# Decoder block on eight cores: x, B, gated products, probabilities, attention outputs and the prefix's normed rows turned by transposing transfers instead of TensorE, scores folded to 128 keys

### What is the reference?

```python
u = rmsnorm(h, g_mix[i])
proj = u @ w_in[i]
q, k, v, z, xbc, dt_raw, g_a, g_s = jnp.split(proj, offsets, axis=-1)
...
# attention: query block of 128 against the block before and its own
qi = jnp.arange(ATTN_BLOCK)[:, None] + ATTN_BLOCK
kj = jnp.arange(2 * ATTN_BLOCK)[None, :]
dist = qi - kj
valid = (dist >= 0)[None] & (dist < WINDOW)[None] & (key_pos >= 0)
scores = jnp.where(valid[None, :, None, None], scores, -jnp.inf)
m = jnp.maximum(scores.max(axis=-1), sink)
e = jnp.exp(scores - m[..., None])
probs = e / (e.sum(axis=-1) + jnp.exp(sink - m))[..., None]
out = jnp.einsum('bnhgqk,bnkhd->bnqhgd', probs, vw)
out_a = attn @ w_attn_br[i]
...
# scan: conv, silu, then per chunk and group
xbc = jax.nn.silu(causal_depthwise_conv(xbc, conv_w[i], conv_b[i]))
cb = jnp.einsum('bclgn,bcsgn->bcgls', cc, bc)
y_diag = jnp.einsum('bcgels,bcsgep->bclgep', cb[:, :, :, None] * decay, xd)
states = jnp.einsum('bclgn,bcgel,bclgep->bcgepn', bc, decay_states, xd)
y = (y_diag + y_off + d_skip * xh)
y = rmsnorm(y * jax.nn.silu(z), g_ssd[i], SSM_NORM_EPS)
out_s = y @ w_ssd_br[i]
merged = jax.nn.sigmoid(g_a) * out_a + jax.nn.sigmoid(g_s) * out_s
# then w_o, a SwiGLU feed-forward, the per-layer embedding gate, a final norm
```

### What does the change do?

TensorE's transposes are taken out (those of the core's own rows at the start stay) and the same tiles are turned by `dma_start_transpose`, all issued by the sync engine: per prefix chunk x (four 128x128 blocks) and B (one), per scan chunk the same and the gated product (four), per attention unit the probabilities (four), per query block the attention outputs (eight), per prefix row tile sixteen. The turned tiles land in SBUF, so the copies out of PSUM go too. XBX and XBX_p are laid out chunk by chunk, so that one transfer reads one row of 512. The scores are not masked by matmuls (but for the first query block): VectorE writes the block before's score over the own block's where k > q (`copy_predicated`), the exponentials then run over 128 keys instead of 256, and GpSimd parts the turned probabilities into the two blocks again with two `affine_select`.

```diff
--- before.py
+++ after.py
@@ -605,8 +615,11 @@
 
                     bk = claim(acc, key, by)
                     for k in range(nk):
-                        ins = e.matmul(out=bk[:, 0:MW], lhsT=wb[:, k, cb * 128:(cb + 1) * 128],
-                                       rhs=src[:, k, tg * MW:(tg + 1) * MW], start=(k == 0), stop=(k == nk - 1))
+                        if src is XBX:
+                            out, rhs = bk[:, 0:MW].rearrange("p (c l) -> p c l", c=4), XBX[:, k // 4, tg * 4:(tg + 1) * 4, k % 4 * 128:(k % 4 + 1) * 128]
+                        else:
+                            out, rhs = bk[:, 0:MW], src[:, k, tg * MW:(tg + 1) * MW]
+                        ins = e.matmul(out=out, lhsT=wb[:, k, cb * 128:(cb + 1) * 128], rhs=rhs, start=(k == 0), stop=(k == nk - 1))
                     ins.then_inc(s_acc, 1)
 
                 def early_proj(key, by, wb, cb, src, a, b):
...
@@ -685,23 +703,12 @@
                             bk = claim(paux, (nm, r), "dve")
                             e.matmul(out=bk[:, 0:NP4], lhsT=CS("fold")[32 * r:32 * (r + 1), :], rhs=tab[32 * r:32 * (r + 1), :], start=True, stop=True).then_inc(s_paux, 1)
 
-                def s1_tokens(s):
-
-                    g, c = s // NT, s % NT
-                    cs = slice(c * 128, (c + 1) * 128)
-                    if c == 0:
-                        e.wait_ge(s_silu, SILU_OF[g])
-                    bk = claim(paux, ("s1", s), "dve").bitcast(BF16)
-                    for i in range(4):
-                        e.transpose(out=bk[:, i * 128:(i + 1) * 128], in_=XBX_p[g % 2][:, i, cs], identity=identb)
-                    e.transpose(out=bk[:, 512:640], in_=XBB_p[:, g % 2, cs], identity=identb).then_inc(s_paux, 1)
-
                 def s1_state(s):
 
                     g, c = s // NT, s % NT
                     bk = claim(stb, ("s1", g), "dve") if c == 0 else stb.bank(("s1", g))
-                    e.wait_ge(s_paux_dve, paux.freed(("s1", s)))
-                    e.matmul(out=bk[:, 0:512], lhsT=Btok_p[s % 2], rhs=xw_p[s % 2], start=(c == 0), stop=(c == NT - 1)).then_inc(s_s1, 1)
+                    e.wait_ge(s_xwp, s + 1)
+                    e.matmul(out=bk[:, 0:512], lhsT=xtk[s % 2][:, 4, :], rhs=xw_p[s % 2], start=(c == 0), stop=(c == NT - 1)).then_inc(s_s1, 1)
 
                 def scores(n):
 
...
@@ -709,44 +716,27 @@
                     if n == 0:
                         e.wait_ge(s_rope, len(ROPE))
                     bk = claim(prb, ("sc", n), "act")
-                    for hh in range(2):
-                        e.matmul(out=bk[:, hh * 512:(hh + 1) * 512], lhsT=identb, rhs=bc(maskb[0 if j else 1].unsqueeze(1), [128, 2, 256]), start=True, stop=False)
+                    if j == 0:
+                        for hh in range(2):
+                            e.matmul(out=bk[:, hh * 512:(hh + 1) * 512], lhsT=identb, rhs=bc(maskb[1].unsqueeze(1), [128, 2, 256]), start=True, stop=False)
                     for i in range(2):
                         for hh in range(2):
                             hs = slice(hh * 64, (hh + 1) * 64)
                             ins = e.matmul(out=bk[:, hh * 512 + i * 256:hh * 512 + (i + 1) * 256], lhsT=QT[hs, b * 4 + hp * 2 + i, j * 128:(j + 1) * 128],
-                                           rhs=KT[hs, b, j * 128:j * 128 + 256], start=False, stop=(i == 1))
+                                           rhs=KT[hs, b, j * 128:j * 128 + 256], start=(j > 0), stop=(j > 0 or i == 1))
                     ins.then_inc(s_pair, 1)
-
-                def probs_turned(n):
-
-                    e.wait_ge(s_ex, n + 1)
-                    bk = claim(paux, ("pt", n), "act").bitcast(BF16)
-                    for kb in range(2):
-                        for i in range(4):
-                            ins = e.transpose(out=bk[:, (kb * 4 + i) * 128:(kb * 4 + i + 1) * 128], in_=attE[n % 2][:, i, kb * 128:(kb + 1) * 128], identity=identb)
-                    ins.then_inc(s_paux, 1)
 
                 def values(n):
 
                     j, u = n // 4, n % 4
                     if n == 0:
                         e.wait_ge(s_vone, 1)
-                    e.wait_ge(s_paux_act, paux.freed(("pt", n)))
+                    e.wait_ge(s_pm, 2 * n + 2)
                     bk = claim(paux, ("pv", n), "dve")
                     for i in range(4):
                         for kb in range(2):
                             ins = e.matmul(out=bk[:, i * 65:(i + 1) * 65], lhsT=attP[n % 2][:, kb * 4 + i, :], rhs=Vt[:, j + kb, u // 2 * 2 + i // 2, :], start=(kb == 0), stop=(kb == 1))
                     ins.then_inc(s_paux, 1)
-
-                def outputs_turned(j):
-
-                    e.wait_ge(s_paux_dve, paux.freed(("pv", 4 * j + 3)))
-                    bk = claim(paux, ("at", j), "act").bitcast(BF16)
-                    for f in range(8):
-                        ins = e.transpose(out=bk[:, f * 128:(f + 1) * 128], in_=attO[:, f * 128:(f + 1) * 128], identity=identb)
-                    ins.then_inc(s_paux, 1)
-
 
                 def exponents(i):
 
...
@@ -758,14 +748,11 @@
                         ins = e.matmul(out=bk[:, c * 128:(c + 1) * 128], lhsT=arep[:, c, :], rhs=C("tri"), start=True, stop=True)
                     ins.then_inc(s_lrp, 1)
 
-                def x_tokens(n):
+                def c_by_b(n):
 
                     g, cs = n // NT, slice(n % NT * 128, (n % NT + 1) * 128)
                     bk = claim(xb, ("x", n), "dve")
-                    for i in range(4):
-                        e.transpose(out=bk.bitcast(BF16)[:, i * 128:(i + 1) * 128], in_=XBX[:, 4 * g + i, cs], identity=identb)
-                    e.transpose(out=bk.bitcast(BF16)[:, 512:640], in_=XBB[:, g, cs], identity=identb)
-                    e.matmul(out=bk[:, 320:448], lhsT=XBB[:, g, cs], rhs=XBB[:, 4 + g, cs], start=True, stop=True).then_inc(s_x, 1)
+                    e.matmul(out=bk[:, 0:128], lhsT=XBB[:, g, cs], rhs=XBB[:, 4 + g, cs], start=True, stop=True).then_inc(s_x, 1)
 
                 def decays(n):
 
...
@@ -820,22 +807,12 @@
                         o = bk[:, i * 128:(i + 1) * 128]
                         if i % 2 == 0:
                             e.wait_ge(s_mt, 2 * n + i // 2 + 1)
-                        e.matmul(out=o, lhsT=XBX[:, 4 * g + i, cs], rhs=dgh[g % 2][:, i, :], start=True, stop=False)
-                        e.matmul(out=o, lhsT=XBX[:, 4 * g + i, cs], rhs=dgl[g % 2][:, i, :], start=False, stop=False)
+                        e.matmul(out=o, lhsT=XBX[:, g, n % NT, i * 128:(i + 1) * 128], rhs=dgh[g % 2][:, i, :], start=True, stop=False)
+                        e.matmul(out=o, lhsT=XBX[:, g, n % NT, i * 128:(i + 1) * 128], rhs=dgl[g % 2][:, i, :], start=False, stop=False)
                         for hh in range(2):
                             h = 2 * i + hh
                             ins = e.matmul(out=o[:, hh * 64:(hh + 1) * 64], lhsT=MT[h // 4][:, h % 4, :], rhs=xd[n % 2][:, h * 64:(h + 1) * 64], start=False, stop=(hh == 1))
                     ins.then_inc(s_yd, 1)
-
-                def v_turned(n):
-
-                    e.wait_ge(s_vg, n + 1)
-                    if n == 0:
-                        e.wait_ge(s_z_dve, zb.freed(("z", 1)))
-                    bk = claim(vtb, ("vt", n), "act").bitcast(BF16)
-                    for i in range(4):
-                        ins = e.transpose(out=bk[:, i * 128:(i + 1) * 128], in_=vg[n % 2][:, i * 128:(i + 1) * 128], identity=identb)
-                    ins.then_inc(s_vt, 1)
 
                 gmix_spread()
                 e.wait_ge(s_cstb, 1)
...
@@ -1052,12 +1026,77 @@
                 for i in range(1, NJ):
                     if i >= NX:
                         e.wait_ge(s_u, i - NX + 1)
+                        if i - NX >= NT:
+                            turn_rows(i - NX)
                     load_rows(i)
+                for i in range(max(NT, NJ - NX), NJ):
+                    e.wait_ge(s_u, i + 1)
+                    turn_rows(i)
+
+                def turn_prefix(n):
+
+                    g, cs = n // NT, slice(n % NT * 128, (n % NT + 1) * 128)
+                    if n % NT == 0:
+                        e.wait_ge(s_silu, SILU_OF[g])
+                    if n >= 2:
+                        e.wait_ge(s_s1, n - 1)
+                    e.dma_start_transpose(out=xtk[n % 2][:, 0:4, :], in_=XBX_p[g % 2][:, n % NT, :]).then_inc(s_xt[n % 2], 16)
+                    e.dma_start_transpose(out=xtk[n % 2][:, 4:5, :], in_=XBB_p[:, g % 2, cs]).then_inc(s_xt[n % 2], 16)
+
+                def turn_probs(n):
+
+                    e.wait_ge(s_ex, n + 1)
+                    if n >= 2:
+                        e.wait_ge(s_paux, paux.filled(("pv", n - 2)))
+                    e.dma_start_transpose(out=attP[n % 2][:, 0:4, :], in_=attE[n % 2].rearrange("p i k -> p (i k)")).then_inc(s_pt[n % 2], 16)
+
+                def turn_outputs(j):
+
+                    e.wait_ge(s_paux_dve, paux.freed(("pv", 4 * j + 3)))
```

(140 more changed lines are left out.)

85 lines of the change are left out of this document (39 added, 46 removed).

### What did one profiled run look like?

How to read it: one execution, slowest core, us unless ns; L and a number is a source line. 1 busy time by engine, 2 the same in 40 slices (tenths; PEclk the granted TensorE clock), 3 DMA queues, 4 the chain that set the end, 5 groups by cost and what they waited for, 6 DMA issues and landing times.

```text
span 2307.3 us, 34028 instructions; the slowest of 8 cores (2304.6 to 2307.5 us)
## 1 busy us (share of the span) xinstructions
PE 2240.4 (97%) x12118; PEld 1066.3 (46%) x12118; DVE 1029.4 (45%) x1558; ACT 657.7 (29%) x1126; POOL 576.3 (25%) x630
## 2 busy tenths in 40 slices
PE   6999999999999999999999999999999999999996
PEld 3544445444555444444444444444444444444443
DVE  5558887887997111121232422322312312315535
ACT  5447555766777101101112000000000000002433
POOL 0220000111776111111143122021021121124665
PEclk9999999999999999999999999999999999999998
DMA  9653152433121544344484364444433344364503
GB/s 236 166 92 65 29 92 40 74 56 64 32 54 29 101 77 79 66 81 83 92 205 78 65 118 73 75 80 83 74 73 73 74 78 88 73 110 73 92 10 137
DMA packets 33797, 192.60 MB, mean 83 GB/s; under 512 B 3681, under 2 KB 5089, under 8 KB 13665
## 3 DMA queue, kind: packets, MB, share of 16 engines
q0 software_dynamic: 23360, 154.94, 37.9%
q1 hardware_dynamic: 9554, 34.18, 4.4%
q10 hardware_dynamic: 720, 1.31, 0.2%
HBM read 336.96 MB, written 8.39 MB: 150 GB/s over the span
## 4 chain that ended last, share of the span: by engine, by line
PE 89%; DVE 5%; ACT 2%; issue 2%; POOL 0%; DMA 0%; DVEq 0%; SPq 0%; ACTq 0%; POOLq 0%
PE pb L608 53%; PE pb L616 13%; PE pb L1007 13%; PE pb L795 2%; ACT arena L1134 1%; DVE arena L1421 1%; DVE arena L1548 1%; PE pair L713 1%; PE pb L653 1%; DVE arena L1564 1%; PE pb L1030 1%; DVE arena L1456 1%; PE pb L727 0%; PE pair L717 0%; PE pair L672 0%
## 5 line engine op out<-in xcount | busy, mean ns | idle before, releaser
L608 PE MATMUL pb<-arena 128*128 128x512 bf16 x5632 | 1222.8, 379 | 1.1 <-DVE arena L1554 0.7
L608 PEld LDWEIGHTS pb<-arena 128*128 128x128 bf16 x5632 | 550.8, 98 | 667.0 <-issue 4.6
L616 PE MATMUL pb<-arena 128*128 128x512 bf16 (+1 forms) x1760 | 391.6, 376 | 0.0
L1007 PE MATMUL pb<-arena 128*128 128x512 bf16 x1408 | 305.2, 379 | 0.3 <-DVE arena L1745 0.3
L1342 ACT ACTIVATE arena<-pb 128x512 f32<-128x512 f32 x88 | 52.3, 597 | 781.6 <-DVE pb L1724 781.6
L616 PEld LDWEIGHTS pb<-arena 128*128 128x128 bf16 x1760 | 165.4, 98 | 187.0 <-issue 4.4
L1707 DVE TENSOR_TENSOR arena<-pb,arena 128x512 f32<-128x512 f32 x224 | 154.8, 691 | 217.0 <-PE pb L1007 144.7
L1007 PEld LDWEIGHTS pb<-arena 128*128 128x128 bf16 x1408 | 137.7, 98 | 166.9 <-issue 1.3
L1724 DVE TENSOR_TENSOR pb<-pb,arena 128x512 f32<-128x512 f32 x120 | 83.9, 700 | 284.1 <-PE pb L608 270.0
L1456 DVE SCALAR_TENSOR_TENSOR arena<-arena 128x1024 f32<-128x1024 f32 x132 | 172.5, 1307 | 15.6 <-ACT arena L1118 9.8
L1745 DVE TENSOR_TENSOR arena<-pb,arena 128x512 bf16<-128x512 f32 x88 | 60.9, 692 | 244.7 <-PE pb L608 244.7
(11 more groups left out here) (222 smaller groups left out, 1921.3 us busy)
## 6 DMA issues: line engine op xcount, KB each, us to landing
arena<-w_in POOLq DMA_DIRECT2D x52, 1024.0 KB, 9.9
arena<-w_gate POOLq DMA_DIRECT2D x22, 1024.0 KB, 9.1
arena<-w_up POOLq DMA_DIRECT2D x22, 1024.0 KB, 9.1
arena<-w_down POOLq DMA_DIRECT2D x20, 1024.0 KB, 9.1
arena<-xr SPq DMA_DIRECT2D x8, 1024.0 KB, 12.8
arena<-xpr SPq DMA_DIRECT2D x8, 1024.0 KB, 12.7
arena<-w_ssd_br POOLq DMA_DIRECT2D x8, 1024.0 KB, 9.0
arena<-w_o POOLq DMA_DIRECT2D x8, 1024.0 KB, 13.7
```

The lines of the kernel that those rows point to most:

```text
L608: ins = e.matmul(out=bk[:, 0:MW], lhsT=wb[:, k, cb * 128:(cb + 1) * 128], rhs=src[:, k, tg * MW:(tg + 1) * MW], start=(k == 0), stop=(k == ...
L616: ins = e.matmul(out=bk[:, 0:b - a], lhsT=wb[:, k, cb * 128:(cb + 1) * 128], rhs=src[:, k, a:b], start=(k == 0), stop=(k == KC - 1))
L1007: ins = e.matmul(out=bk[:, 0:MW], lhsT=wdn[cp][0][:, k, cb * 128:(cb + 1) * 128], rhs=ACTT[:, ring + k, tg * MW:(tg + 1) * MW], start=(k = ...
```

### How fast was the old version?

| | |
|---|---|
| Median of 3 runs | 2311.37 us (2310.42 to 2311.93) |
| Profiled execution, its own time | 2309.83 us |
| Its span, slowest core (all cores) | 2307.5 us (2304.6 to 2307.5) |
| TensorE matmul busy | 2240.4 us, 97% |
| VectorE, ScalarE, GpSimd busy | 1029.4, 657.7, 576.3 us |
| Granted TensorE clock, mean | 0.996 |
| Transfers of gss (sync queue, 256 KB each) | 3.4 us from issue to landing |
| Scan stage (first to last z matmul and its tail) | about 556 to 750 us |

### What was predicted before the run?

TensorE was taken to bound the touched part, narrowly, until VectorE becomes the limit. The start, two convolution windows and scan gave -9 -40 -9 -2, about -60 us: likeliest 2252 us, range 2215 to 2325.

### Did it help?

Slower: a run takes 5.8% more time than it did.

The changed kernel takes 2446.34 us against 2311.65 us: a ratio of 1.0578 (95% interval 1.0562 to 1.0594), about 134 us slower. In some executions one or both dies ran slower, in this kernel as in the others (up to 2785 us); the two medians include such executions, the ratio and the undisturbed ranges (2440.11 to 2449.49 against 2310.42 to 2311.93 us) do not.

What follows compares the result with a forecast made beforehand.

Steps and rivals of the forecast that it cites:

- The count of removed work: On TensorE: 896 transposes (69 to 88 us) and 56 of 64 mask matmuls (17 us) go, 86 to 105 us together.
- the forecast's parts by window: TensorE time removed: 9 us before 110 us, about 60 from 110 to 450, 14 to 556, 20 to 30 in the scan.
- slower a chance of 19%: Transposing transfers take some 10 us to land; each scan chunk waits 3 us (+95 us), prefix products too; about 2345 us; 0.19.
- the scan 2 us shorter: Scan, 556 to 750 us: of 20 to 30 us TensorE time removed, little is gained, -2 us.
- The queue closes a loop: Scan: x is sent only after the gated product (644.7 us), needed at about 648; 3.4 us left, gain probably eaten by waits.
- the way from issue to landing at 3.4 us: Scan: landing time taken from the sync queue's 256 KB transfers, set against the 3.4 us left for x.
- VectorE would only lose small copies: VectorE loses only small copies, about 10 us from 110 to 450 us and 7 us in the scan.
- -9 us forecast: Start, before 110 us: 9 us of TensorE time removed makes it 9 us shorter.
- -40 and -9 us forecast: From 110 to 450 us, 340 us become about 300; from 450 to 556 us, 106 become about 97.

### Why was the prediction wrong?

The forecast was 2252 us (2215 to 2325); the kernel took 2446 us. The count of removed work was right: 952 TensorE instructions fewer, by their times in the trace before worth 86 to 105 us (the forecast's parts by window add up to a little more, 103 to 113, which decided nothing). The prices of what replaced them were wrong: in every stretch the transfers were priced at nothing or at the gain alone. The forecast had given slower a chance of 19%, at 2345 us, if a transposing transfer took some 10 us to land and held up every chunk of the scan by 3 us. The direction came true, that mechanism only in part: the median transfer landed after 2.5 us, and only 37 of 208, all of them with a 1 MB load under way beside them, took over 6 us, up to 43 us.

**The main cause is the scan, 258.3 us instead of 186.4 (in the medians of the cores 257.0 instead of 185.8), by two effects of one step: x is now turned by a transfer into SBUF.** The forecast had the scan 2 us shorter.

*The queue closes a loop.* The forecast saw it: x for a later chunk is sent only after the gated product, and there were 3.4 us to spare. It priced the way from issue to landing at 3.4 us, from 256 KB plain transfers, and booked only the loss of the gain. What it left out is the queue's own time and the weight loads. Each transposing transfer holds the sync queue for 1.2 us in the median, whether it turns four 128x128 blocks (1.17 to 1.19) or one (1.20), and three stand in a row: the timeline of one chunk has 5.8 us from the end of the gated product to the start of x's products. And a transfer of x that meets two weight loads lands after up to 15.6 us instead of 2.7. Of VectorE's 59.0 us of waits for x and B 32.8 us are three waits behind such loads, the other 26.2 us nineteen of 0.5 to 2.7 us. With nothing changed but the order, x ahead of an older chunk's gated product, the waits fell to 11.6 us and the scan to 231.8 us. That is 26.5 us, for both kinds of wait together; no run took them apart.

*VectorE's products of x became slow.* The forecast said that VectorE would only lose small copies. But its two products per chunk, which read x from PSUM and the factor from SBUF in a steady 0.68 us, now read both from SBUF and take 0.68 to 1.76 us, median 1.47 (1.69 with the loop open, when 61 of 64 meet an instruction of GpSimd and not 53). With TensorE turning x into PSUM once more and all transfers kept, they took 0.68 again and the scan 201.5 us: another 30.3 us. In the timeline a pair that took 2.36 us lies beside a product of GpSimd of 1.67 us, which takes 1.27 us at other times. The Trainium skill, SBUF — State Buffer, section "Who interferes with whom", says that a VectorE instruction with two SBUF inputs contends with a GpSimd instruction that reads SBUF, and one with at most one SBUF input, outside its 2-port modes, does not. By that rule this product alone changes class in the scan, and the 0.68 and 1.47 us agree. The trace agrees too: the 102 products of the eight cores that had no GpSimd instruction beside them took 0.68 to 0.69 us from SBUF, and the 137 that had one all the way 1.75 in the median. No run took GpSimd's work away, and one product that lay wholly beside a GpSimd product took 0.69 us, so which of its instructions count stays open.

What the 15 us are by which 201.5 exceeds 186.4 was not tested. VectorE still waited 20.3 us for the transfers there, in five waits, of which the longest three (7.4, 7.0 and 3.5 us) follow weight loads; TensorE's mean granted clock was 0.94 instead of 0.99.

**The start: -9 us forecast, +29.5 measured.** Only the 9 us of transposes were in the sum; eight transfers of 512 KB close to a time when the DMA engines are already 79% busy (the first 110 us of the kernel before) were taken as free. From 100 to 145 us the hardware queue moved 0.87 MB in packets that took 85.3% of the engines' time, VectorE stood 33.9 us in one wait, and a 1 MB weight load beside them took 40.5 us instead of 11.8. With the rows alone back on TensorE the stretch was 149.2 us again. The slowest core shows the most of it: in the medians of the eight cores the start grew by 18.1 us, and 17.3 of them came back.

**The convolution: -40 and -9 us forecast, +25.1 measured.** Its first 340 us were to become about 300, with VectorE as the next limit. VectorE's busy time did not fall by the 10 us of its copies, it rose by 10 (338.8 us of 433, before 328.8 of 407), and it waited 42.7 us for turned prefix tiles and TensorE 43.2 us behind it. With prefix x and B alone back on TensorE the stretch took 409.4 us (-23.2). Of the 42.7 us, 34.5 are six waits for tiles that were being turned beside a 1 MB weight load. These transfers also share one queue in order with the probabilities', and the queue stood 190 us for ScalarE's exponentials; what that order costs was not tried.

**Even so the freed TensorE time gave nothing.** With only the attention changed, 320 transposes and 56 mask matmuls (42 us in the trace before) are off TensorE, and the convolution stretch is 414.5 us, not below 407.5 (in the medians 408.8 against 406.3). In it the mean granted clock is 0.95 (before 1.00), TensorE is busy 375 of 414 us (before 388 of 407, so only 13 us less), and VectorE 340 us instead of 329: a predicated copy of 0.69 us and a maximum of 0.69 in place of one of 1.22, and f32 convolution taps of 1.33 us instead of 1.28. What share each has was not measured, and whether TensorE's idle gaps lower its clock was not tried. In the whole kernel that part gave nothing: a ratio of 1.0029 (0.9999 to 1.0059).

The parts, each read in its own stretch on the slowest cores, are 29 us (rows), 23 (prefix), 26.5 (the order on the queue), 30 (slow products, once the order was changed) and 15 (what is left in the scan). With 7 us that are a remainder (2 in the convolution, 5 behind the scan, where the gated product alone back on TensorE took 6) they make the 131 us between the two spans. In the medians of the cores, which differ by 121 us, the same parts are 17, 28, 23.5, 34 and 14. The two effects in the scan were undone one on top of the other, and another order could divide the sum differently.

The other mis-sized term was a landing time taken from 256 KB plain transfers. By the profiles of the two kernels, the 25.2 MB that the change added to the hardware queue (59.38 against 34.18 MB) raised its share from 4.4% of 2307 us to 11.8% of 2439 us, about 186 us of packet time more, hence 135 GB/s; the plain ones went at 34.18 MB in 4.4% of 2307 us, 337 GB/s. These are estimates from the packets' time, which beside other transfers holds some waiting; in the 16 us from 641 us on, with transposes alone (0.71 MB in 22.8% of the engines' time), it is about 195 GB/s. The Trainium skill, Advanced Engine Details and Errata, section "X-Bar Transpose (TRN2)", states that transposing transfers are as fast as regular ones; here they were not, at 240 bytes a packet (25.2 MB in 104,960 packets), and the measurement decides.

### What carries over to other kernels?

Price a transfer that replaces an instruction by the issuing queue's time for each (1.2 us here), by what stands before it in that queue, and by its landing time beside the largest loads that it can meet (up to 15.6 us for x here, where the median is 2.7); then ask which tile now waits for the one ahead of it. When an operand moves from PSUM to SBUF, look at what GpSimd does at that time: VectorE's product doubled without a term in any sum. And time taken off a 97% busy TensorE is gained only if the next engine (here VectorE, 81% to 90% busy) has room and every new hand-over is shorter than the slack.

### What did the runs show of the hardware that was not expected?

- A transposing transfer holds the sync queue 1.17 to 1.20 us in the median for 32 KB and for 128 KB alike (up to 7.2), and lands 2.5 us (median of 208) after issue; one of 512 KB held it 6.0 us at 71 us of the span and 27.9 us at 102, beside 1 MB loads.
- Transposes and plain loads slow each other: a 1 MB weight load landed after 40.5 us beside 512 KB transposes, 11.8 without them; a 128 KB transpose after 10.7 to 15.6 us beside two weight loads in the scan, 2.5 in the median.
- VectorE 128x512 bf16 product: 0.68 us with one input in PSUM, 0.68 to 1.76 with both in SBUF; with both in SBUF and no GpSimd instruction beside it 0.68 to 0.69 (102 of them).
- The mean granted clock was 0.89 in the scan of the changed kernel, 0.94 with the queue's order changed and the products read from PSUM, 0.99 before; the longest z matmul took 634 ns after and 389 before. TensorE is idle more in that stretch, 61 us instead of 9; what the clock costs there was not measured.
